# Head norms, gates and key/value compression of an attention mixer in one block

**Profile.** One profiled execution on the slowest core, in us unless ns is written; L12 is line 12 of the kernel. 1 busy time (PEld: TensorE's weight loads), 2 busy tenths in 40 slices (PEclk: granted clock), 3 DMA queues, 4 the chain that ended last, 5 costly groups with the idle time before them and its releaser, 6 DMA issues. The chain is left out here.

```text
span 4020.9 us, 44366 instructions
## 1 busy us (share of the span) xinstructions
PE 3358.5 (84%) x17211; PEld 2133.2 (53%) x17211; DVE 1307.9 (33%) x2014; ACT 1008.5 (25%) x1698; POOL 367.7 (9%) x601
## 2 busy tenths in 40 slices
PE   7968889999896999999768777977979757978985
PEld 5735566878664787876523222334669734323322
DVE  3133334332545433224431000126955253101113
ACT  2213332221334222124321111113422222111111
POOL 1002220000300000000000000011213120000000
PEclk9869999999998999999889889988989978989997
DMA  7124433323311333232079999831121015999993
GB/s 184 32 81 167 163 95 84 93 82 86 94 39 50 89 93 95 68 105 74 32 298 391 393 392 393 308 123 40 53 72 23 20 45 218 387 392 392 386 392 124
DMA packets 442083, 668.39 MB, mean 166 GB/s; under 512 B 86676, under 2 KB 310849, under 8 KB 440649
## 3 DMA queue, kind: packets, MB, share of 16 engines
q1 hardware_dynamic: 415833, 600.40, 43.0%
q0 software_dynamic: 11936, 34.85, 2.9%
q10 hardware_dynamic: 14160, 30.94, 2.1%
HBM read 630.98 MB, written 35.13 MB: 166 GB/s over the span
## 5 line engine op out<-in xcount | busy, mean ns | idle before, releaser
L1828 PE MATMUL moe_ps<-moe_wgu,moe_xbT 128*64 128x512 f32 x2496 | 601.2, 638 | 124.0 <-DMA moe_wdn<-in_moe_w_down 122.8
L1828 PEld LDWEIGHTS moe_ps<-moe_wgu,moe_xbT 128*64 128x64 f32 x2496 | 189.8, 147 | 527.1 <-issue 525.6
L1839 PE MATMUL moe_ps<-moe_wdn,moe_hT 128*64 128x512 f32 x1248 | 285.0, 598 | 36.9 <-ACT moe_hT L1895 36.9
L181 PE MATMUL ffn_in_ps<-ffn_xhi,ffn_in_whi 128*128 128x512 f32 x704 | 280.6, 399 | 14.1 <-DVE ffn_xlo L323 14.1
L182 PE MATMUL ffn_in_ps<-ffn_xlo,ffn_in_whi 128*128 128x512 f32 x704 | 280.1, 398 | 0.0
L183 PE MATMUL ffn_in_ps<-ffn_xhi,ffn_in_wlo 128*128 128x512 f32 x704 | 279.9, 398 | 0.0
L2002 DVE TENSOR_TENSOR moe_gated_h<-moe_gated_h,moe_ps 128x256 f32<-128x256 f32 x78 | 32.8, 421 | 690.2 <-ACT moe_gated_h L1892 690.2
L1892 ACT ACT_TABLE_LOAD x78 | 100.1, 1283 | 469.0 <-issue 469.0
L1839 PEld LDWEIGHTS moe_ps<-moe_wdn,moe_hT 128*64 128x64 f32 x1248 | 82.7, 136 | 189.1 <-issue 133.6
L2006 DVE COPY moe_y<-moe_ps 128x512 f32<-128x512 f32 x78 | 53.9, 692 | 345.2 <-PE moe_ps L1839 345.2
L181 PEld LDWEIGHTS ffn_in_ps<-ffn_xhi,ffn_in_whi 128*128 128x128 f32 x704 | 133.3, 189 | 47.9 <-issue 15.6
(11 more groups left out here) (659 smaller groups left out, 6210.7 us busy)
## 6 DMA issues: line engine op xcount, KB each, us to landing
moe_wgu<-in_moe_w_gu SPq DMA_DIRECT2D x64, 4096.0 KB, 32.0
moe_wdn<-in_moe_w_down SPq DMA_DIRECT2D x64, 2048.0 KB, 31.9
ffn_came<-in_ffn_w_in SPq DMA_DIRECT2D x88, 512.0 KB, 5.0
na_modw<-in_ada_w SPq DMA_DIRECT2D x10, 4096.0 KB, 12.4
expert_rows<-moe_y ACTq DMA_DIRECT2D x156, 128.0 KB, 6.2
da_in_w<-in_attn_w_qkv SPq DMA_DIRECT2D x12, 1024.0 KB, 5.2
ro_w<-in_rw_w_rkv SPq DMA_DIRECT2D x24, 512.0 KB, 4.4
ffn_came<-in_ffn_w_out SPq DMA_DIRECT2D x8, 1408.0 KB, 7.2
```

The lines of the kernel that those rows point to most:

```text
L181: nc.tensor.matmul(ps[0:width, slot * tiles + o], whi[:, slot, k, cols], xhi[:, k], start=(k == 0), stop=False)
L1828: last = nc.tensor.matmul(psGU[q * BLK:(q + 1) * BLK], xbT[:, k], cols[:, q], start=(k == 0), stop=(k == KD - 1))
L1839: last = nc.tensor.matmul(psY[q * BLK:(q + 1) * BLK], hT[:, k % 2, (k // 2) * BLK:(k // 2 + 1) * BLK], wdn[:, s, k, q * 512:(q + 1) * 512] ...
```

**Old kernel.**

| | us |
|---|---|
| time, median of 3 runs (lowest to highest) | 4028.33 (4026.57 to 4030.95) |
| time of the profiled execution | 4022.71 |
| its span | 4020.9 |
| TensorE matmuls busy, whole span | 3358.5 (84%) |
| VectorE busy | 1307.9 (33%) |
| ScalarE busy | 1008.5 (25%) |
| GpSimd busy | 367.7 (9%) |
| mean granted TensorE clock, share of full speed | 0.92 |

**Computes.**

```python
def compress(t, pos, w1, w2):            # t: (B, S, G, DH)
    ch = t.reshape(B, S // 16, 16, G, DH)
    blocks = jnp.concatenate([ch[:, :-1], ch[:, 1:]], axis=2) + pos[:, None, :]
    flat = jnp.transpose(blocks, (0, 1, 3, 2, 4)).reshape(B, S // 16 - 1, G, 32 * DH)
    return jax.nn.silu(flat @ w1) @ w2

def nsa_mixer(h, w_in, w_out, cmp_pos, cmp_w1, cmp_w2, q_gain, k_gain):
    proj = h @ w_in                      # S = 512, D = 1024
    q, k_c, v_c, k_s, v_s, k_w, v_w, g = jnp.split(proj, splits, axis=-1)
    q = rms_norm(q.reshape(B, S, 16, 64), q_gain)
    k_c = rms_norm(compress(kv(k_c), cmp_pos[0], cmp_w1[0], cmp_w2[0]), k_gain[0])
    v_c = compress(kv(v_c), cmp_pos[1], cmp_w1[1], cmp_w2[1])
    k_s = rms_norm(kv(k_s), k_gain[1])
    k_w = rms_norm(kv(k_w), k_gain[2])
    gates = jax.nn.sigmoid(g).reshape(B, S, G, 4, 3)
    ...                                  # attention over the three branches
    return o @ w_out
```

**Patch.** The two blocks become one. The gates' product, which had 128x128 pieces of the activations as weights and 48 moving columns in f32 (64 matmuls), now has the 48 gate columns as weights and 512 tokens moving, in three F32R products like the in-projection (24 matmuls). Its result is transposed back by four small transposes after the sigmoid. The small loads (`pos`, `wg`, `w2`) are issued at the end of the in-projection's DMA list, GpSimd zeroes `kz`, `kcz`, `vcz` and builds `sel` inside the in-projection's block, and the 4 MB of `w1` are issued at the start of the new block with one semaphore for each half. TensorE's list interleaves the two former blocks; squares, spreading and value transposes use four buffers each instead of two, and the rows of the compression two instead of one. The removed lines are those of the two blocks shown above.

```diff
         xhi = x_scope.enter_context(nc.sbuf_tensor("nsa_xhi", [P, KD, SEQ], F32R))
         xlo = x_scope.enter_context(nc.sbuf_tensor("nsa_xlo", [P, KD, SEQ], F32R))
-        dense(B, "nsa_in", 10, 2, KD, P, P, loads, None, unrolled=True, xhi=xhi, xlo=xlo, norm=norm, early=early,
+        wg = x_scope.enter_context(nc.sbuf_tensor("nsa_wg", [P, KD, 48], F32))
+        w2 = x_scope.enter_context(nc.sbuf_tensor("cp_w2", [P, 2, 2, HD], F32))
+        pos = x_scope.enter_context(nc.sbuf_tensor("cp_pos", [16, 2, P], F32))
+        sel = x_scope.enter_context(nc.sbuf_tensor("cp_sel", [P, 2, 2, HD], F32))
...
+        def small_loads(sp):
+            sp.dma_start(pos[:], A["nsa_cmp_pos"][0].rearrange("v (s q) d -> s v (q d)", q=2)).then_inc(small_loaded, 16)
+            sp.dma_start(wg[:], w_in[:, :, 2560:2608]).then_inc(small_loaded, 16)
+            sp.dma_start(w2[:], A["nsa_cmp_w2"][0].rearrange("v (k p) n -> p v k n", p=P)).then_inc(small_loaded, 16)
+        def clear(pool):
+            for h in range(2):
+                for a in range(2):
+                    nc.gpsimd.tensor_copy(sel[:, h, a], B.ident[:, h * HD:(h + 1) * HD])
+            for T in (kz, kcz, vcz):
+                nc.gpsimd.memset(T[:], 0.0)
+        dense(B, "nsa_in", 10, 2, KD, P, P, loads, None, unrolled=True, xhi=xhi, xlo=xlo, norm=norm, early=early, pool_body=clear, sp_tail=small_loads,
               act_body=lambda i, slot, ps: nc.scalar.activation(projT[:, 2 * i:2 * i + 2], ps, ACT.Copy))
         with ExitStack() as s2:
...
+            whi_g = s2.enter_context(nc.sbuf_tensor("cp_whi_g", [P, KD, 48], F32R))
+            wlo_g = s2.enter_context(nc.sbuf_tensor("cp_wlo_g", [P, KD, 48], F32R))
+            gT = s2.enter_context(nc.sbuf_tensor("cp_gT", [48, SEQ], F32))
+            rstd = s2.enter_context(nc.sbuf_tensor("cp_rstd", [24, SEQ], F32))
+            w1 = s2.enter_context(nc.sbuf_tensor("cp_w1", [P, 2, 16, 256], F32))
+            w2d = s2.enter_context(nc.sbuf_tensor("cp_w2d", [P, 2, P], F32))
+            posT = s2.enter_context(nc.sbuf_tensor("cp_posT", [P, 2, 16], F32))
+            dup = s2.enter_context(nc.sbuf_tensor("cp_dup", [P, 4, SEQ], F32))
+            first_rows = s2.enter_context(nc.sbuf_tensor("cp_rows", [P, 16, 4, NC], F32))
+            hid = s2.enter_context(nc.sbuf_tensor("cp_hid", [P, 2, 4 * NC], F32))
+            ksq = s2.enter_context(nc.sbuf_tensor("cp_ksq", [P, 4 * NC], F32))
+            sq = early.w[:].rearrange("p k c -> p (k c)").rearrange("p (u c) -> p u c", c=SEQ)
+            dead = projT[:, KC:KC + 4].rearrange("p t c -> p (t c)")[:, 0:64 * NC]
+            rows = (first_rows, dead.rearrange("p (s g c) -> p s g c", g=4, c=NC))
+            psD = s2.enter_context(nc.psum_tensor("cp_psD", [P, 4, SEQ], F32))
+            psS = norm.ps[:]
+            psT = s2.enter_context(nc.psum_tensor("cp_psT", [P, SEQ], F32))
+            psH = s2.enter_context(nc.psum_tensor("cp_psH", [P, 2, 2, P], F32))
+            psR = (psH[:, 0], psT[:, 0:2 * P].rearrange("p (o c) -> p o c", c=P))
+            psO = s2.enter_context(nc.psum_tensor("cp_psO", [P, SEQ], F32))
+            psG = psS[:, 0:TC * 64].rearrange("p (c n) -> p c n", n=64)
+            psV = psO[:, 0:4 * HD].rearrange("p (g d) -> p g d", d=HD)
+            psN = psO[:, 256:256 + 4 * NC]
+            psP = psO[:, 384:416]
+            turn = (psS, psT, psH[:].rearrange("p v o c -> p (v o c)"), psS)
...
             block = s2.enter_context(nc.Block())
             @block.sync
             def _(sp):
...
+                for v in range(2):
+                    sp.dma_start(w1[:, v], A["nsa_cmp_w1"][0, v].rearrange("(k p) n -> p k n", p=P)).then_inc(w1_loaded[v], 16)
             @block.tensor
             def _(pe):
...
+                def double(v):
                     for g in range(4):
                         last = nc.tensor.matmul(psD[:, g], sel[:, g % 2].rearrange("p a d -> p (a d)"), projT[:, KC + 2 * v + g // 2], start=True, stop=True)
                     last.then_inc(doubled, 1)
...
+                def hide(v, o, s0, s1):
+                    for s in range(s0, s1):
+                        last = nc.tensor.matmul(psR[v][:, o, 0:4 * NC], w1[:, v, s, o * P:(o + 1) * P], rows[v][:, s].rearrange("p g c -> p (g c)"),
+                                                start=(s == 0), stop=(s == 15))
+                    return last
+                def spread_out(u):
+                    nc.tensor.matmul(psD[:, u % 4], B.half_out[:, u].rearrange("r h d -> r (h d)"), rstd[:], start=True, stop=True).then_inc(spread, 1)
+                double(0)
+                pe.wait_ge(small_loaded, 48)
+                for v in range(2):
+                    last = nc.tensor.transpose(psP[:, v * 16:(v + 1) * 16], pos[:, v], B.ident[0:16, 0:16])
+                last.then_inc(pos_turned, 1)
+                for v, t in enumerate((VS, VS + 1, VW, VW + 1)):
+                    if v == 3:
+                        pe.wait_ge(v_taken, 1)
+                    for c in range(TC):
+                        last = nc.tensor.transpose(turn[v][:, c * P:(c + 1) * P], projT[:, t, c * P:(c + 1) * P], B.ident[:])
+                    last.then_inc(turned, 1)
+                pe.wait_ge(copied, 1)
+                double(1)
+                pe.wait_ge(v_taken, 4)
+                for u in range(12):
+                    pe.wait_ge(squared, u + 1)
+                    nc.tensor.matmul(psS[0:24], B.half_in[:, u], sq[:, u % 4], start=(u == 0), stop=(u == 11)).then_inc(summed, 1)
+                pe.wait_ge(gate_lo, 1)
+                for k in range(KD):
+                    nc.tensor.matmul(psT[0:48], whi_g[:, k], xhi[:, k], start=(k == 0), stop=False)
+                    nc.tensor.matmul(psT[0:48], whi_g[:, k], xlo[:, k], start=False, stop=False)
+                    last = nc.tensor.matmul(psT[0:48], wlo_g[:, k], xhi[:, k], start=False, stop=(k == KD - 1))
+                last.then_inc(gate_sums, 1)
+                pe.wait_ge(w1_loaded[0], 16)
+                pe.wait_ge(rows_built, 1)
+                hide(0, 0, 0, 16)
+                hide(0, 1, 0, 16).then_inc(hidden, 1)
+                pe.wait_ge(rooted, 1)
+                pe.wait_ge(gate_done, 1)
+                for c in range(TC):
+                    last = nc.tensor.transpose(psG[:, c, 0:48], gT[:, c * P:(c + 1) * P], B.ident[0:48, 0:48])
+                last.then_inc(gated, 1)
+                pe.wait_ge(w1_loaded[1], 16)
+                pe.wait_ge(rows_built, 2)
+                hide(1, 0, 0, 16)
+                pe.wait_ge(activated, 1)
+                pe.wait_ge(w2_doubled, 1)
+                for k in range(2):
+                    last = nc.tensor.matmul(psO[:, 0:4 * NC], w2d[:, k], hid[:, k], start=(k == 0), stop=(k == 1))
+                last.then_inc(keys_made, 1)
+                hide(1, 1, 0, 8)
+                pe.wait_ge(keys_squared, 1)
+                nc.tensor.matmul(psN, B.ones_p[:], ksq[:], start=True, stop=True).then_inc(keys_summed, 1)
+                hide(1, 1, 8, 16).then_inc(hidden, 1)
+                pe.wait_ge(copied, 2)
+                pe.wait_ge(inverted, 1)
+                for u in range(4):
+                    spread_out(u)
+                pe.wait_ge(activated, 2)
+                pe.wait_ge(keys_taken, 1)
+                for g in range(4):
+                    for k in range(2):
+                        for i in range(TC):
+                            last = nc.tensor.matmul(psV[i * 32:i * 32 + NC, g], hid[:, k, g * NC:(g + 1) * NC], w2[:, 1, k], start=(k == 0), stop=(k == 1))
+                last.then_inc(values_made, 1)
+                for u in range(4, 12):
+                    pe.wait_ge(scaled, u - 3)
+                    spread_out(u)
+            @block.scalar
+            def _(act):
+                def square(u):
+                    nc.scalar.activation(sq[:, u % 4], projT[:, HEADED[u]], ACT.Square).then_inc(squared, 1)
+                act.wait_ge(small_loaded, 48)
+                nc.scalar.activation(whi_g[:], wg[:], ACT.Copy).then_inc(gate_hi, 1)
+                for u in range(4):
+                    square(u)
+                for v in range(4):
+                    act.wait_ge(turned, v + 1)
+                    nc.scalar.activation(vnat[:, :, v], turn[v].rearrange("p (c d) -> p c d", d=P), ACT.Copy).then_inc(v_taken, 1)
+                for u in range(4, 12):
+                    act.wait_ge(summed, u - 3)
+                    square(u)
+                act.wait_ge(summed, 12)
+                nc.scalar.activation(rstd[:], psS[0:24], ACT.Sqrt, bias=B.eps_rms[0:24, 0:1]).then_inc(rooted, 1)
+                act.wait_ge(gate_sums, 1)
+                nc.scalar.activation(gT[:], psT[0:48], ACT.Sigmoid).then_inc(gate_done, 1)
+                act.wait_ge(hidden, 1)
+                nc.scalar.activation(hid[:], psR[0][:, :, 0:4 * NC], ACT.Silu).then_inc(activated, 1)
+                act.wait_ge(gated, 1)
+                for a in range(2):
```

(156 more changed lines are left out.)

**Effect.** Run time went down by 1.4%.

| | before | after |
|---|---|---|
| time, median (lowest to highest), us | 4029.64 (4026.57 to 4031.64), 4 runs | 3966.32 (3963.90 to 3976.34), 4 runs |
| profiled execution, us | 4022.71 | 3963.90 |
| its span, us | 4020.9 | 3962.0 |
| mean granted clock | 0.92 | 0.926 |

The ratio of the times is 0.9856, with a 95% interval of 0.9841 to 0.9871. On 4029.64 us that is 58 us less (52 to 64); the two medians differ by 63.3 us, near the upper end of that interval. The two profiled spans differ by 58.9 us.

What follows compares the result with a forecast made beforehand. The prediction took one serial chain, mainly TensorE, to bound the 129 us between in-projection and attention. A new stretch of 67 us saves 62, less 6 for the clock: 4028 - 56 = 3972 us, range 3958 to 3989.

Steps and rivals of the forecast that it cites:

- That what is cut there leaves the total: From the in-projection's last eviction to attention's first matmul, 129 us, nothing else overlaps, so cuts should leave the total.
- The waits that go: Before attention, TensorE's 17.6 us wait for the compression's weights and most of its 8.7 us waits for rows go.
- The gates at 24 x 0.23 = 5.5 us: 24 F32R matmuls replace the long gate product of 22 us, at 0.23 us each: 5.5 us at full clock.
- The hidden products at 2 x 10.3 = 20.6 us: The compression's two hidden products, priced at 10.3 us each from the kernel before, take 20.6 us of the new stretch.
- The clock, 6 us: Sums and gates one behind the other, and narrow spreads at the end, may lower the clock: 6 us allowed.
- The sum: The new stretch before attention takes 67 us, 62 fewer; with the clock's 6 us, 56 us less in total.
- The strongest way to the slower side: Half clock through block and attention's start, GpSimd's clearing delaying VectorE; 67 us must reach 134, giving 4033 us; slower 0.01.

**Why the prediction was right.**

The measured outcome, 0.9856 of the time before or 58 us less, has one main cause: the chain between in-projection and attention, which nothing else overlapped, went from 129.1 to 69.6 us. TensorE, the main link of that chain, waited 31.3 us less and was busy 28.2 us less. Four kernels divide the gain into three parts. With the compression's weights loaded one block earlier and nothing else changed, the stretch lost 15.6 us and the kernel's ratio was 0.9961. Putting the old gate product back into the new kernel cost 20.8 us, of which about 3 were a fall of the clock ahead of that product, and its ratio to the kernel before was 0.9908 instead of 0.9856. The difference between these two kernels, 23.2 us, belongs to the single block with the interleaved order and the rows built ahead; 17.5 us of it are waits, and no run takes this part further apart.

- **That what is cut there leaves the total.** Right. 59.5 us went from the stretch and 58.9 from the span. Attention, up to the out-projection, gave back 5.1 us, which the prediction did not have. Its first 10 us ran at a clock of 0.50, not 0.83, which makes about 3.3 us by an estimate from these clocks; the rest is open. The untouched stages behind happened to be 4.9 us shorter.
- **The waits that go.** The prediction had the 17.6 us wait for the compression's weights and most of two waits of 8.7 us for its rows disappear. Right: TensorE's idle time in the stretch fell from 40.2 to 8.9 us. The forecast allowed 7 us for waits and the boundary. Left were 3.3 us for VectorE's copies, 2.4 us for the compressed keys, 1.4 and 1.9 us at the block's two ends.
- **The gates at 24 x 0.23 = 5.5 us.** Right: 5.6 us, for 21.8 us of the old form. The 16 us are not all a saving of work: in its first 6 us, at full clock, the old form took 0.22 us for each of its 64 matmuls, which would make 14 us in all; the other 8 us were the clock.
- **The hidden products at 2 x 10.3 = 20.6 us.** Mis-sized. These are the first matrix products of the compression, on 124 columns. They took 7.30 + 3.84 + 1.95 + 1.95 = 15.0 us. The 10.3 came from a row of the kernel before over which the clock was 0.70, and in the new order they ran at 1.00.
- **The clock, 6 us.** Right in size, and right in one of its two places. The forecast named the sums and gates, one behind the other, and the narrow spreads at the end, the matmuls that spread the 24 rows of norms over 128. The clock stayed at 1.00 through sums and gates. It fell behind the first four spreads at 208.7 us, and the twelve spreads took 3.70 + 14.02 = 17.7 us instead of the forecast's 10.8, which is 6.9 us.
- **The sum.** Forecast for the stretch were 67 us, 73 with the clock's allowance; measured were 69.6. The mis-sized hidden products (5.6 us too high) were partly made up by waits (1.9 us too low) and the clock in the spreads (0.9 us too low). In the total the stretch, 3.4 us shorter than forecast, and the loss in attention (5.1 us, not foreseen) work against each other, and the stages behind gave 4.9 us by scatter. That the forecast of 56 us less comes so near to the measured 58 is in part luck.

The strongest way to the slower side needed the forecast stretch of 67 us to double to 134 us. GpSimd's clearing moved nothing that counts: it ran from 41.7 to 47.0 us, and the last eviction came at 159.15 us, against 158.67.

The Trainium skill, on the page TensorE: Matmul & The Clock Gate, in the section "HAM oscillation — how this bites in real kernels", puts falls of the clock down to stretches in which TensorE waits for data between bursts. The fall at 177.3 us in the kernel before doesn't fit that: the window from 177 to 193 us shows TensorE busy for 16.00 of 16.00 us at a clock of 0.51. The measurement decides here.

**What to carry to other kernels.**

Between two large stages, look for a run of small blocks in which one engine after the other waits: the price of each wait stands in the list of waits, and loads issued one block earlier can take a whole one away (17.6 us here; 14.0 us of idle time were saved, as two short waits took its place). For a product with few output columns, make the few columns the weights and let the long side move: 64 products of 48 columns took 21.8 us, 24 products of 512 columns 5.6 us. When you price work that moves, read the clock of the row you price it from; a row at 0.70 overstated the hidden products by 5.6 us.

**What the runs showed of the hardware that was not expected.**

TensorE's clock fell to half while the engine was busy without a gap: 6 us into the 48-column product in the kernel before (at 177.3 us), some 5 us into it with only the loads moved ahead, and 6 us into it in the new kernel with that product put back.

It also fell in spreads whose operands had 24 of 128 rows, while TensorE was busy without a gap: 4 us into them in the old kernel with new gates (between 183 and 190 us, 0.75 on average), and 3 us into them in the old kernel with only the loads moved ahead. In the new kernel it fell at 208.7 us, just behind the first four, 3.9 us after they began. In each of these kernels it then stayed at half to the end of the spreads. In the new kernel with those operands padded to 128 rows the clock was at full speed until 214 us, fell for 3.4 us and came back while the spreads still ran. What made it fall there, behind the 31-column products, stays open.

Behind short waits the same work met a fall in one execution and not in another. The second doubling, behind a wait of 3.1 to 3.4 us, took 3.70 us in the new kernel, 5.12 with the padded operands and 6.75 with the old gate product. The sums, behind a wait of 2.0 us, took 10.69 us in the kernel before and 12.34 us both with new gates alone and with the loads alone moved ahead. So a difference of 1.4 to 3 us between two single traces of this stretch shows nothing of an edit by itself.
